# A second copy of x, laid out by columns, in place of transposes; the last rows stored in pieces

### What does this kernel compute?

```python
h = _rmsnorm(x, g_mix)                     # x * rsqrt(mean(x*x) + eps) * g_mix
u = h @ w_in                               # 256 x 2048 @ 2048 x 2048
mixed = concat(pooling(u), fourier(u))     # each with a projection
x = x + mixed @ w_out
x = x + _hier_moe(_rmsnorm(x, g_ffn))      # 16 experts, gate, up and down: top 2 of one group
y = _rmsnorm(x, g_final)
```

### What does the change do?

The kernel gets x a second time, transposed on its way in (`x_cols`, 2048 x 256, made from x on the host as another layout of the input). The loads of x by rows at the start become loads of x by columns into `mid` (`cols_in`), from which ScalarE and VectorE take `tr_hi` and `tr_lo`; the transposes go; of the blank products, the eight after the first transposes go and nine more stand at the very start. x by rows is loaded in four pieces after the small tables, ahead of the slabs of column block 1. At the end the first rows (t = 0) are scaled and stored in pieces of 512 columns before ScalarE squares the second rows, the mean takes three of the four sums and the root adds the fourth as its bias.

```diff
+LAST_PIECES = (((0, BLK), (BLK, D // 2)), ((0, D // 2),))
 WARM = (8, 6, 4, 2)
-BLANKS = 10
+BLANKS = 19
...
+        cols_in = mid[:].rearrange("p a h n -> p (a h n)").rearrange("p (k t) -> p k t", k=KK)
...
-            def load_x(g):
-                sp.dma_start(xs[:, :, g * BLK:(g + 1) * BLK],
-                             x.rearrange("(t p) n -> p t n", p=P)[:, :, g * BLK:(g + 1) * BLK]).then_inc(x_in[g], 16)
+            def load_columns(g):
+                sp.dma_start(cols_in[:, g * KPB:(g + 1) * KPB],
+                             x_cols.rearrange("(g p k) t -> g p k t", p=P, k=KPB)[g]).then_inc(x_in[g], 16)
+
+            def load_rows(b):
+                sp.dma_start(xs[:, :, b * BLK:(b + 1) * BLK],
+                             x.rearrange("(t p) n -> p t n", p=P)[:, :, b * BLK:(b + 1) * BLK]).then_inc(x_rows, 16)
...
             for b in range(NB):
                 for g in range(NB):
                     if b or g:
                         load_slab(w_in_v, b, g, 0)
                     if b == 0 and 1 <= g < NB - 1:
-                        load_x(g + 1)
+                        load_columns(g + 1)
                 if b == 0:
                     load_small()
+                    for n in range(NB):
+                        load_rows(n)
...
             for t in range(TC):
-                for ready, a, b in ((y_act, 0, D // 2), (y_dve, D // 2, D)):
-                    sp.wait_ge(ready, t + 1)
-                    sp.dma_start(out[t * P:(t + 1) * P, a:b], y[t][:, a:b]).then_inc(out_done, 16)
+                for i, (a, b) in enumerate(LAST_PIECES[t]):
+                    for ready, at in ((y_dve, D // 2), (y_act, 0)):
+                        sp.wait_ge(ready, t * len(LAST_PIECES[0]) + i + 1)
+                        sp.dma_start(out[t * P:(t + 1) * P, at + a:at + b], y[t][:, at + a:at + b]).then_inc(out_done, 16)
...
-            turn_x(0)
-            for _ in range(WARM[0]):
-                nc.tensor.matmul(bank[0][:, 0:P], tiles[:, 0:P], tiles[:, P:SEQ], start=True, stop=True)
...
-                        if b == 0 and h == 0 and g + 1 < NB:
-                            turn_x(g + 1)
...
             def h_block(g, chunks=range(KPB)):
+                act.wait_ge(x_in[g], 16)
                 for k in chunks:
-                    if k % 2 == 0:
-                        act.wait_ge(x_turned, 2 * g + k // 2 + 1)
                     kk = g * KPB + k
-                    src = bank[4 + (g % 2) * 2 + k // 2][:, (k % 2) * SEQ:(k % 2 + 1) * SEQ]
-                    nc.scalar.mul(tr_hi[:, kk], src, gmix[:, kk:kk + 1]).then_inc(h_hi, 1)
+                    nc.scalar.mul(tr_hi[:, kk], cols_in[:, kk], gmix[:, kk:kk + 1]).then_inc(h_hi, 1)
...
                     if b == 1 and g < TC:
+                        act.wait_ge(h_lo, KK)
+                        act.wait_ge(x_rows, 16 * NB)
                         nc.scalar.activation(mid[:, g].rearrange("p h n -> p (h n)"), xs[:, g], ACT.Square,
                                              accum_out=ssq[:, g, 0:1]).then_inc(squares, 1)
...
                 act.wait_ge(last_mean, t + 1)
-                nc.scalar.activation(rms[:, t:t + 1], rms[:, t:t + 1], ACT.Sqrt).then_inc(last_root, 1)
+                act.wait_ge(last_squares, 1 + 2 * TC + 2 * (t + 1))
+                nc.scalar.activation(root[:, t:t + 1], ssq[:, t, NB - 1:NB], ACT.Sqrt, bias=rms[:, t:t + 1],
+                                     scale=1.0 / D).then_inc(last_root, 1)
...
-                nc.scalar.mul(y[t][:, 0:D // 2], y[t][:, 0:D // 2], rinv[:, t:t + 1]).then_inc(y_act, 1)
+                for a, b in LAST_PIECES[t]:
+                    nc.scalar.mul(y[t][:, a:b], y[t][:, a:b], rinv[:, t:t + 1]).then_inc(y_act, 1)
...
-                last_square(0)
-                last_square(1)
-                last_square(2)
-                last_sqrt(0)
-                last_square(3)
-                last_scale(0)
-                last_sqrt(1)
-                last_scale(1)
+                for t in range(TC):
+                    last_square(2 * t)
+                    last_square(2 * t + 1)
+                    last_sqrt(t)
+                    last_scale(t)
...
-                    dve.wait_ge(h_hi, (kk // 2 + 1) * 2)
-                    src = bank[4 + (g % 2) * 2 + k // 2][:, (k % 2) * SEQ:(k % 2 + 1) * SEQ]
-                    nc.vector.scalar_tensor_tensor(out=tr_lo[:, kk], in0=src, scalar=gmix[:, kk:kk + 1],
+                    dve.wait_ge(h_hi, kk + 1)
+                    nc.vector.scalar_tensor_tensor(out=tr_lo[:, kk], in0=cols_in[:, kk], scalar=gmix[:, kk:kk + 1],
...
-                dve.wait_ge(last_squares, 1 + 2 * TC + 2 * (t + 1))
-                nc.vector.tensor_reduce(rms[:, t:t + 1], ssq[:, t], AX.X, ALU.add).then_inc(reduced, 1)
+                dve.wait_ge(last_squares, 1 + 2 * TC + 2 * t + 1)
+                nc.vector.tensor_reduce(rms[:, t:t + 1], ssq[:, t, 0:NB - 1], AX.X, ALU.add).then_inc(reduced, 1)
...
-                cols = slice(D // 2, D)
-                nc.vector.scalar_tensor_tensor(out=y[t][:, cols], in0=xs[:, t, cols], scalar=rinv[:, t:t + 1],
-                                               in1=gfin[:, cols], op0=ALU.mult, op1=ALU.mult).then_inc(y_dve, 1)
+                for a, b in LAST_PIECES[t]:
+                    cols = slice(D // 2 + a, D // 2 + b)
+                    nc.vector.scalar_tensor_tensor(out=y[t][:, cols], in0=xs[:, t, cols], scalar=rinv[:, t:t + 1],
+                                                   in1=gfin[:, cols], op0=ALU.mult, op1=ALU.mult).then_inc(y_dve, 1)
...
+                mean_of(0, last_reduced)
                 last_add(2)
-                mean_of(0, last_reduced)
+                last_out(0)
                 last_add(3)
-                last_out(0)
                 mean_of(1, last_reduced)
                 last_out(1)
```

More of the change, by code:

```diff
@@ L78, in build @@
           b_group_router, w_expert_router, b_expert_router, w_gate, w_up, w_down, g_final,
-          consts, dft_tokens, dft_channels, pool_windows, out):
+          consts, dft_tokens, dft_channels, pool_windows, x_cols, out):
     f32, f32r, i32 = mybir.dt.float32, mybir.dt.float32r, mybir.dt.int32
@@ L110, in build @@
         rinv = sb("rinv", [P, TC])
+        root = sb("root", [P, TC])
         rinv2 = sb("rinv2", [P, TC])
@@ L205, in build @@
         gfin_in = sem("gfin_in")
-        x_turned = sem("x_turned")
+        x_rows = sem("x_rows")
         h_hi = sem("h_hi")
@@ L411, in load_small @@
                     sp.dma_start(bias[:, first:first + n], b.unsqueeze(0).to_broadcast([P, n])).then_inc(small_in, 16)
-            load_x(0)
+            load_columns(0)
             for k, landed in enumerate((quarter_in, half_in)):
@@ L418, in _ @@
                          w_in_v[0, 0][:, KPB // 2:]).then_inc(slot_full[0], 16)
-            load_x(1)
+            load_columns(1)
             for b in range(NB):
@@ L489, in _ @@
             sp.dma_start(gfin[:], g_final.unsqueeze(0).to_broadcast([P, D])).then_inc(gfin_in, 16)
+            stored = 0
             for t in range(TC):
-                for ready, a, b in ((y_act, 0, D // 2), (y_dve, D // 2, D)):
-                    sp.wait_ge(ready, t + 1)
-                    sp.dma_start(out[t * P:(t + 1) * P, a:b], y[t][:, a:b]).then_inc(out_done, 16)
-            sp.wait_ge(out_done, 16 * 2 * TC)
+                for i, (a, b) in enumerate(LAST_PIECES[t]):
+                    for ready, at in ((y_dve, D // 2), (y_act, 0)):
+                        sp.wait_ge(ready, t * len(LAST_PIECES[0]) + i + 1)
+                        sp.dma_start(out[t * P:(t + 1) * P, at + a:at + b], y[t][:, at + a:at + b]).then_inc(out_done, 16)
+                        stored += 1
+            sp.wait_ge(out_done, 16 * stored)
         @block.tensor
@@ L511, in keep_warm @@
                     nc.tensor.matmul(bank[0][:, 0:width], ident, cst[:, 0:width], start=True, stop=True)
[L513 to L524, removed]
             def half_products(b, g, h, before):
@@ L1211, in _ @@
                 act.wait_ge(more_squares, 2 * TC + 1)
-                for i in range(2 * TC):
-                    last_square(i, False)
                 for t in range(TC):
+                    last_square(2 * t, False)
+                    last_square(2 * t + 1, False)
                     last_sqrt(t)
@@ L1370, in _ @@
                                         ALU.subtract).then_inc(unit_dve, 1)
+            dve.wait_ge(x_rows, 16 * NB)
             def x2_block(b):
@@ L1620, in last_out @@
                 dve.wait_ge(last_root, t + 1)
-                nc.vector.reciprocal(rinv[:, t:t + 1], rms[:, t:t + 1]).then_inc(last_rinv, 1)
+                nc.vector.reciprocal(rinv[:, t:t + 1], root[:, t:t + 1]).then_inc(last_rinv, 1)
                 dve.wait_ge(last_rinv, t + 1)
@@ L1747 @@
     given.update(tables())
+    given["x_cols"] = np.ascontiguousarray(given["x"].T)
```

### What did one profiled run look like?

How to read it: one execution, slowest core, us unless ns; L and a number is a source line. 1 busy time by engine, 2 the same in 40 slices (tenths; PEclk the granted TensorE clock), 3 DMA queues, 4 the chain that set the end, 5 groups by cost and what they waited for, 6 DMA issues and landing times.

```text
span 691.4 us, 7403 instructions
## 1 busy us (share of the span) xinstructions
PE 651.6 (94%) x3104; PEld 360.7 (52%) x3104; DVE 223.4 (32%) x379; ACT 146.7 (21%) x226; POOL 14.3 (2%) x12
## 2 busy tenths in 40 slices
PE   9999999999999999999999998899888999988992
PEld 8878889887788543334443333344333444423331
DVE  4544537354554621211241121131121114102124
ACT  4474435344445100100100000000010000000034
POOL 0000000002200000000000000000000000000002
PEclk9999999999999999999999999999999999999997
DMA  9999851155956799999999999999999999999993
GB/s 320 283 387 342 299 183 62 61 183 185 411 192 217 281 415 420 424 419 431 427 428 426 430 427 428 423 433 428 423 426 433 428 425 428 429 426 421 415 395 142
DMA packets 44597, 244.65 MB, mean 354 GB/s; under 512 B 6032, under 2 KB 8464, under 8 KB 29072
## 3 DMA queue, kind: packets, MB, share of 16 engines
q1 hardware_dynamic: 44416, 244.05, 87.5%
q10 hardware_dynamic: 144, 0.07, 0.1%
HBM read 242.02 MB, written 2.10 MB: 353 GB/s over the span
## 4 chain that ended last, share of the span: by engine, by line
PE 80%; DMA 13%; DVE 3%; issue 1%; ACT 1%; SPq 0%; DVEq 0%; ACTq 0%
PE bank L767 29%; PE bank L797 10%; DMA twin<-in_w_down 9%; PE bank L535 8%; PE bank L537 8%; PE bank L536 8%; DMA twin<-in_w_up 3%; PE bank L825 3%; PE bank L730 2%; PE bank L817 2%; PE bank L732 2%; PE bank L826 2%; DMA twin<-in_w_in 1%; PE bank L622 1%; PE bank L631 1%
## 5 line engine op out<-in xcount | busy, mean ns | idle before, releaser
L767 PE MATMUL bank<-twin,picked 128*64 128x512 f32 x1016 | 232.1, 603 | 11.2 <-issue 6.2
L767 PEld LDWEIGHTS bank<-twin,picked 128*64 128x64 f32 x1016 | 72.7, 138 | 147.5 <-issue 146.2
L797 PE MATMUL bank<-twin,act_cols 128*64 128x512 f32 x440 | 100.3, 603 | 6.0 <-DMA twin<-in_w_down 5.8
L1279 DVE TENSOR_TENSOR w_lo<-twin,w_hi 128x1024 fp32r<-128x1024 f32 x63 | 77.1, 1225 | 85.2 <-ACT w_hi L1002 85.2
L535 PE MATMUL bank<-w_hi,tr_hi 128*128 128x512 f32 x252 | 100.3, 398 | 0.4 <-DVE w_lo L1279 0.3
L537 PE MATMUL bank<-w_hi,tr_lo 128*128 128x512 f32 x252 | 98.5, 391 | 0.0
L536 PE MATMUL bank<-w_lo,tr_hi 128*128 128x512 f32 x252 | 98.3, 390 | 0.0
L1002 ACT CAST w_hi<-twin 128x1024 fp32r<-128x1024 f32 x63 | 66.0, 1049 | 93.1 <-PE bank L537 90.4
L1494 DVE TENSOR_TENSOR xs<-bank,xs 128x512 f32<-128x512 f32 x64 | 41.2, 686 | 88.5 <-PE bank L826 88.5
L797 PEld LDWEIGHTS bank<-twin,act_cols 128*64 128x64 f32 x440 | 33.4, 138 | 65.3 <-issue 64.2
L1126 ACT CAST expert_hi<-bank 128x512 fp32r<-128x512 f32 x32 | 17.9, 587 | 179.7 <-PE bank L797 106.2
(11 more groups left out here) (157 smaller groups left out, 390.3 us busy)
## 6 DMA issues: line engine op xcount, KB each, us to landing
twin<-in_w_gate SPq DMA_DIRECT2D x22, 2048.0 KB, 20.5
twin<-in_w_up SPq DMA_DIRECT2D x22, 2048.0 KB, 20.9
twin<-in_w_down SPq DMA_DIRECT2D x20, 2048.0 KB, 21.1
twin<-in_w_down SPq DMA_DIRECT2D x23, 1024.0 KB, 12.1
twin<-in_w_up SPq DMA_DIRECT2D x20, 1024.0 KB, 10.1
twin<-in_w_gate SPq DMA_DIRECT2D x19, 1024.0 KB, 9.1
twin<-in_w_out SPq DMA_DIRECT2D x16, 1024.0 KB, 5.1
twin<-in_w_in SPq DMA_DIRECT2D x15, 1024.0 KB, 11.9
```

The lines of the kernel that those rows point to most:

```text
L767: last = nc.tensor.matmul(bank[which][e * CAP:(e + 1) * CAP, :], picked[:, kk, at:at + CAP], slot[slabs[e]][:, k * BLK:(k + 1) * BLK], sta ...
L797: last = nc.tensor.matmul(bank[2 + n][e * CAP:(e + 1) * CAP, :], act_cols[:, c, e * CAP:(e + 1) * CAP], slot[slabs[e]][:, n * BLK:(n + 1) ...
L1279: nc.vector.tensor_tensor(w_lo[:, h], slot[j % MIX_SLOTS][:, h * HALF:(h + 1) * HALF], w_hi[:, h].bitcast(f32), ALU.subtract).then_inc(lo_ ...
```

### How fast was the old version?

| | |
|---|---|
| time, median of 3 | 693.56 us (693.37 to 694.44) |
| profiled execution | 693.23 us, span 691.4 us |
| TensorE busy | 651.6 us (94%) |
| VectorE, ScalarE busy | 223.4 us, 146.7 us |
| moved by DMA | 244.65 MB, mean 354 GB/s |
| chain that ended last | PE 80%, DMA 13%, DVE 3% |

### What was expected?

The prediction took TensorE in the mixing stage (to about 240 us), then the stream of expert weights, as the bound. It summed 693.56 + 0.6 - 0.2 to about 694.0 us, range 692.3 to 695.3.

### Faster or slower?

Run time went up by 0.57%.

| | before | after |
|---|---|---|
| time, median | 694.44 us (693.37 to 695.22, 5 runs) | 698.14 us (696.94 to 700.4, 5 runs) |
| ratio | | 1.0057 [1.0044, 1.007] |
| span of the profiled execution | 691.4 us | 696.4 us |
| moved by DMA | 244.65 MB | 246.73 MB |

The kernel became slower, by about 4 us (0.57% of 694). The two profiled executions lie 5.0 us apart; the one of before was among its quicker ones (693.23 us).

What follows compares the result with a forecast made beforehand.

Steps and rivals of the forecast that it cites:

- The slab's landing: First w_in slab of column block 1, behind 2.1 MB of x by rows: lands at 33.4 us, products about 35.7.
- The price of a late slab: Column block 1's products start at about 35.7 us instead of 34.6, counted as +1.1 us.
- The half microsecond given back: If x by columns moves a little faster at the start, half a microsecond comes back, leaving +0.6 us.
- The transposes: Column block 0, mixing stage: removal for the first two blocks gives nothing; the other two, at most 2.2 us, leave 0.9.
- The tail: Final stores: half of y leaves some 1.7 us earlier, second rows' last product ends later, near 686.4 us; -0.2 us.
- Passing through: A mixing stage shift should reach the end, since the first expert loads wait for slots that stage frees.
- The slower case: Rows and slab share queues, slab lands later than 34 us, later last store in tail: 695.6 us; chance 0.23.

### Why was the prediction wrong?

**The main cause.** The change loads x by rows, 2.1 MB, in the queue ahead of the first slab of w_in for column block 1. That slab's cast began at 33.76 us, when the DMA had brought the slab, where it had begun at 32.07 us. TensorE had nothing to do for 2.67 us, and then ran at a granted clock of about 0.5 (1.2 GHz): nine products took 3.73 us, where the same nine took 2.16 at full clock, in the kernel with blank products in the wait. The load alone, added to the kernel before (where ScalarE then waits for it ahead of its squares, and nothing else is changed), took it from 693.33 to 699.63 us, ratio 1.008 [1.0061, 1.0099]; moving the loads behind that slab, in the changed kernel with the tail of the kernel before, took it from 698.93 to 694.23 us. The whole change measured 1.0057 [1.0044, 1.007], about 4 us. The DMA engines were fully busy at that point, at 385 to 398 GB/s. The Trainium skill says the same of the order, in "DMA: Bandwidth & Descriptors", section "Queues, rings and completion order": each DMA engine consumes descriptors in the order of its ring. The trace agrees: with the rows in front the cast began at 33.76 us and waited for the DMA; with the rows behind the slab it began at 31.48 us, its wait ended by TensorE, not by the DMA.

**The slab's landing: right in this trace, early for others.** The prediction added the transfer rates up to a landing at 33.4 us and products at 35.7; measured were 33.76 and 36.12. In the three other kernels with the rows in front of the slab the cast began at 34.62, 34.66 and 35.25 us, so that part of the agreement is luck; what made them later is open.

**The price of a late slab: wrong, and this is the step that failed.** The prediction took the products' start, 34.6 to 35.7 us, as the whole loss: +1.1 us, then +0.6. The start did move from 34.57 to 36.12 us, by 1.55 us. But the engine did not resume at its old speed: nine products took 3.73 us instead of 2.16 (a product every 0.43 us, not every 0.23), another 1.57, and 1.55 + 1.57 = 3.1 is nearly all of the 3.26 us by which the cast after the first roots was late. With ten blank products in the wait the clock stayed at 1.00, the slab still late, and the kernel took 696.48 us; at the same lateness the traces with and without the blanks differ by 1.65 us. The Trainium skill's page "TensorE: Matmul & The Clock Gate", section "What's actually happening", says that "the default state is throttled, and activity releases the throttle"; by that rule an idle stretch costs twice, and the windows agree (1.00 up to the wait, 0.62 and 0.53 after it). The rows of before could not show it, since TensorE never stood still in that stretch, and the prediction put no term on it: it never worked out how long the engine would be idle, only when it would start.

**The half microsecond given back: wrong.** The prediction hoped that x by columns would move a little faster and that the late slab would land half a microsecond earlier for it. The start of the kernel did gain: the cast for the second slab of column block 0, which waits for the DMA, began at 11.99 instead of 12.91 us (12.07 to 12.70 us in the five other kernels with x by columns), and the last small table was issued a microsecond earlier. No run tells whether the layout of x or the earlier issue does this. The late slab did not gain: its cast began at 33.76 us where the sum without that half had 33.4.

**The transposes: right in kind, half the size.** The prediction gave 0.9 us for two of them. From the first product with the second slab to the last product of column block 0 the kernel before took 34.35 - 16.05 = 18.30 us and the changed one 33.06 - 15.15 = 17.91: 0.4 us for the two. As forecast, the products of a block then wait for the cast, the low part and two low rows of x; that wait is 0.5 us a block in the changed kernel. With the rows of x loaded in two pieces behind two slabs, so that no slab is late, the cast after the roots began 1.17 us before that of the kernel before (47.99 against 49.16); 0.84 us of it comes from the second slab's earlier landing (its cast at 12.07 against 12.91 us) and 0.33 from the transposes. That kernel took 692.92 us beside 693.33, ratio 0.9991 [0.998, 1.0002]. With all the rows behind the first slab the second slab was late instead and TensorE waited 0.75 us: 694.6 us, no gain.

**The tail: nearly right.** The prediction expected the second rows' last product later, the stores earlier, and -0.2 us in all. With the old tail put back the changed kernel took 698.93 us, with the new one 698.14, and the intervals of their ratios to before overlap. Ends of the last product, counted from the first product of the last scatter: 7.5 us before, 8.5 after, so 1.0 us later where 0.7 was forecast; the whole tail took 13.2 to 13.6 us with the old order and 13.2 to 13.9 with the new, and no gain of 0.2 us can be told in that.

**Passing through: right.** The prediction let a shift of the mixing stage reach the end. It was 3.26 us at 52 us and 3.35 at 231 us. The two profiled executions differ by 5.0 us; of the rest 0.9 arises between the router and the last scatter and 0.7 in the tail. One trace of each does not tell whether that belongs to the change. Most of the 0.9 is more likely a spread between traces: from the rows picked for the experts at about 320 us (316.99 before, 320.41 after) to the last scatter the kernel before took 361.3 us and the changed one 362.1, but the changed one took 361.1 with the rows behind the slab and 361.0 with the blank products.

**What was given as the other side.** The slower case, 695.6 us, rested on a landing later than 34 us and a later last store. In the trace of the change the slab's cast began at 33.76 us, almost where the sum had put it, and the time went past that case all the same, because of the clock. Three other kernels with the same load in front of the slab had casts from 34.62 us on, so the later landing was a real possibility too.

### What carries over to other kernels?

A load that is moved off the first use still stands in a queue: look up which transfer is directly behind it and how long the engine that needs that transfer can wait. Here 2.1 MB more in front of one slab cost 6.3 us, and the two transposes had cost 0.4. Price a new wait of this length on TensorE as the wait plus the slow products after it. Put the bytes where the loads behind them can wait: here 1 MB behind each of two slabs held nothing up, and 2.1 MB behind one of them made TensorE wait 0.75 us. Blank products in the wait won back the second part only (1.65 us).

### What did the runs show of the hardware?

- In the changed kernel a wait of 2.67 us in an otherwise full stretch was followed by a clock of about 0.5 until 39.85 us. With the rows added to the kernel before, the wait was 2.86 us; six products then still came at the full rate, and only after them eight came every 0.4 (39.10 to 42.47 us). With the old tail in the changed kernel the wait was 2.94 us, and eight came slowly after four quick ones (38.05 to 41.41 us). So the slow stretch cost about the same each time, 1.5 to 1.6 us, and did not always begin with the first product after the wait. Waits of 1.72 us (at 15 us in the kernel after) and of 0.75 us (all the rows behind the first slab) were followed by a clock of 1.00.
- The code of the router is the same in every kernel here, and yet the granted clock in its stretch differs from trace to trace: 1.00 throughout before and after, 0.50 from 230 to 232 us in the change with the rows behind the first slab. From the first selection matrix (it picks the tokens of an expert) to the first expert product took 2.9 us in four traces (before, 227.91 to 230.84) and 4.2 to 4.4 in the other four (rows behind the first slab, 228.17 to 232.41). In two of the four quick ones the clock had fallen shortly before, between 222 and 227 us, and the stretch up to the router took 0.4 to 0.7 us longer there. In the other six TensorE waits about 1.0 us for VectorE just ahead of this stretch; in two of those six the clock stayed at 1.00. So a later milestone of a single trace can be off by above 1 us for this reason. Whether executions of one and the same kernel differ as much is likely but not shown, since each kernel has one trace. Of the moment at which the clock is released, the Trainium skill says, in "TensorE: Matmul & The Clock Gate", section "What's actually happening", that the same kernel can differ from run to run; no run here shows that moment for one kernel twice.

Windows of the change with all the rows behind the first slab (last columns: granted clock, DMA share, GB/s):

```profile
228.00:230.00 2.00, 1.91 (x14) 1.72 (x14) 1.52 (x7) 0.88 (x2) 0.00 (x0) 0.84 1.00 414
230.00:232.00 2.00, 2.00 (x11) 2.00 (x11) 0.69 (x1) 0.00 (x0) 0.00 (x0) 0.50 0.53 221
```
